# Gelu values stored four blocks at a time, in room taken from the descriptor scratch

**Profile.** One profiled execution on the slowest core, in us unless ns is written; L12 is line 12 of the kernel. 1 busy time (PEld: TensorE's weight loads), 2 busy tenths in 40 slices (PEclk: granted clock), 3 DMA queues, 4 the chain that ended last, 5 costly groups with the idle time before them and its releaser, 6 DMA issues.

```text
span 1424.1 us, 22569 instructions
## 1 busy us (share of the span) xinstructions
PE 1396.8 (98%) x8225; PEld 1227.4 (86%) x8225; DVE 1204.0 (85%) x2671; ACT 586.9 (41%) x888; POOL 774.1 (54%) x541
## 2 busy tenths in 40 slices
PE   8999999999999999999999999999999999999998
PEld 4888877788899999999999999788888888888886
DVE  5787869767899979999996797888888888898987
ACT  4433144633434434555554443443433333333333
POOL 0230100014569996655657855487876776777760
PEclk9999999999999999999999999999999999999999
DMA  9872333225369998899999979999999999999993
GB/s 376 308 276 90 119 134 102 61 74 165 98 209 330 322 318 283 297 392 388 382 404 387 396 295 359 399 413 416 418 416 369 390 410 402 407 403 406 414 401 152
DMA packets 165061, 440.82 MB, mean 310 GB/s; under 512 B 14832, under 2 KB 63728, under 8 KB 164976
## 3 DMA queue, kind: packets, MB, share of 16 engines
q1 hardware_dynamic: 74048, 195.52, 37.2%
q0 software_dynamic: 51264, 186.67, 34.1%
q10 hardware_dynamic: 39664, 57.58, 10.8%
HBM read 398.40 MB, written 41.29 MB: 309 GB/s over the span
## 4 chain that ended last, share of the span: by engine, by line
PE 74%; DVE 10%; DMA 8%; ACT 3%; POOL 2%; issue 2%; SPq 1%; another core or an unknown queue 0%; ACTq 0%; DVEq 0%; POOLq 0%
PE ps L1979 23%; PE ps L1980 23%; PE ps L1981 23%; DMA blk_raw<-u_t 5%; DVE rows L1730 2%; PE ps L2386 1%; DMA rows<-u_nat,ids 1%; DVE ws_lo L1891 1%; DMA ada_w<-w_ada 1%; ACT ws_hi L1116 1%; PE ps L2325 1%; DMA rows<-u_nat,few_row_ids 1%; POOL rows L788 1%; PE ps L1996 1%; DVE one_plain L1855 0%
## 5 line engine op out<-in xcount | busy, mean ns | idle before, releaser
L1979 PE MATMUL ps<-vs_hi,coef_hi 128*128 128x512 f32 x768 | 299.0, 389 | 2.0 <-DVE coef_lo L1936 2.0
L1980 PE MATMUL ps<-vs_lo,coef_hi 128*128 128x512 f32 x768 | 298.8, 389 | 0.0
L1981 PE MATMUL ps<-vs_hi,coef_lo 128*128 128x512 f32 x768 | 298.8, 389 | 0.0
L1979 PE MATMUL ps<-hT_hi,ws_hi 128*128 128x320 f32 (+1 forms) x832 | 275.0, 331 | 3.6 <-DVE ws_lo L1891 2.3
L1981 PE MATMUL ps<-hT_hi,ws_lo 128*128 128x320 f32 (+1 forms) x832 | 269.9, 324 | 0.0
L1980 PE MATMUL ps<-hT_lo,ws_hi 128*128 128x320 f32 (+1 forms) x832 | 269.9, 324 | 0.0
L1730 DVE CUSTOM_DVE_ANT_0 rows<-rows,ps 128x1024 f32<-128x1024 f32 x192 | 226.4, 1215 | 26.5 <-DMA rows<-u_nat,ids 15.3
L823 POOL TENSOR_TENSOR vs_lo<-blk_raw,vs_hi 128x1024 fp32r<-128x1024 f32 x60 | 144.8, 2413 | 84.1 <-DVE coef_lo L1936 83.8
L788 POOL DMA_INDIRECT rows<-u_nat,ids x128 | 144.4, 1128 | 56.4 <-DVE sp_act L1730 26.7
L1170 ACT ACTIVATE vs_hi<-blk_raw 128x1024 fp32r<-128x1024 f32 x128 | 135.0, 1055 | 92.5 <-PE ps L1981 83.1
L1979 PEld LDWEIGHTS ps<-vs_hi,coef_hi 128*128 128x128 f32 x768 | 144.1, 188 | 32.8 <-DVE coef_lo L1936 2.8
(11 more groups left out here) (359 smaller groups left out, 2695.3 us busy)
## 6 DMA issues: line engine op xcount, KB each, us to landing
blk_raw<-u_t SPq DMA_DIRECT2D x128, 512.0 KB
blk_raw<-v_nat SPq DMA_DIRECT2D x128, 512.0 KB
g_dram<-g_buf ACTq DMA_DIRECT2D x124, 160.0 KB
grp_g<-g_dram ACTq DMA_DIRECT2D x31, 640.0 KB
w_dram<-w_stage SPq DMA_DIRECT2D x32, 512.0 KB
grp_w<-w_dram ACTq DMA_DIRECT2D x31, 512.0 KB
part_w<-w_ada POOLq DMA_DIRECT2D x24, 512.0 KB, 6.0
raw<-w_in SPq DMA_DIRECT2D x20, 512.0 KB, 6.2
```

The source lines that it names most:

```text
L1979: pe.matmul(o, lh, rh, start=start, stop=False, skip_group_check=True)
L1980: pe.matmul(o, lh, rl, start=False, stop=False, skip_group_check=True)
L1981: return pe.matmul(o, ll, rh, start=False, stop=stop, skip_group_check=True)
```

**Timings so far.**

- median of three runs: 1424.89 us (1422.2 to 1427.56)
- the profiled execution's span: 1424.1 us
- TensorE busy: 1396.8 us (98%), mean granted clock 0.999
- VectorE, GpSimd, ScalarE busy: 1204.0, 774.1, 586.9 us
- first to last gelu into the three buffers: 387.3 to 878.9 us
- stores of gelu values: 124 of 160 KB, 326 ns to issue one (median)
- TensorE's wait for the copies into the weight stage: 3.5 us in all, 5 times
- DMA: 440.82 MB, mean 310 GB/s

**Reference program.**

```python
def block(args):
    hx, idx, w = args                      # tokens, 128 expert numbers each, softmax weights
    ue = jnp.take(u, idx, axis=0)
    act = jnp.einsum('td,tkd->tk', hx, ue).astype(jnp.float32)
    coef = (w * jax.nn.gelu(act, approximate=False)).astype(h.dtype)
    ve = jnp.take(v, idx, axis=0)
    return jnp.einsum('tk,tkd->td', coef, ve)
```

**Change tried.** The descriptor scratch gets 4096 instead of 16384 bytes in each partition. In the room that falls free, from 4608 up to `base`, lie two buffers of four blocks' gelu values each; ScalarE stores a buffer when its fourth block is done, so there are 31 stores of 640 KB (5120 bytes in each partition). The wait for a buffer comes once in four blocks; the first blocks no longer wait for the part of SBUF that the old buffers shared with the raw weights. The loads of the last two groups wait for the store of their buffer.

```diff
-G_BUFS = 3
+G_BUFS = 2
...
+        free_at = 4096 + 512
...
-        g_buf = at("g_buf", rD + 8 * K, [G_BUFS, NU])
+        g_buf = at("g_buf", free_at, [G_BUFS, GRP, NU])
...
-                if b >= G_BUFS:
-
-                    act.wait_ge(g_out[b % G_BUFS], 16 * (b // G_BUFS))
-                else:
-                    act.wait_ge(split_lo, n_units - 1)
-                act.activation(g_buf[:, b % G_BUFS, :], ps[:, b % 2, 0:NU], ACT.Gelu).then_inc(gelu_done, 1)
-                act.wait_ge(gelu_done, b + 1)
-                act.dma_start(g_dram[:, b * NU:(b + 1) * NU], g_buf[:, b % G_BUFS, :]).then_inc(g_out[b % G_BUFS], 16)
+                g, k = divmod(b, GRP)
+                if g >= G_BUFS and k == 0:
+
+                    act.wait_ge(g_out[g % G_BUFS], 16 * (g // G_BUFS))
+                act.activation(g_buf[:, g % G_BUFS, k, :], ps[:, b % 2, 0:NU], ACT.Gelu).then_inc(gelu_done, 1)
+                if k == GRP - 1:
+                    act.wait_ge(gelu_done, b + 1)
+                    act.dma_start(g_dram[:, g * GRP * NU:(g + 1) * GRP * NU],
+                                  g_buf[:, g % G_BUFS, :, :].rearrange("p k n -> p (k n)")).then_inc(g_out[g % G_BUFS], 16)
...
-                    if g + BUFS == GROUPS_V - 1:
-                        for i in range(G_BUFS):
-                            act.wait_ge(g_out[i], 16 * len(range(i, EB - RES, G_BUFS)))
+                    if g + BUFS >= GROUPS_V - G_BUFS:
+                        i = (g + BUFS) % G_BUFS
+                        act.wait_ge(g_out[i], 16 * len(range(i, GROUPS_V, G_BUFS)))
                     load_group(g + BUFS)
...
-    nc = bacc.Bacc("TRN2", target_bir_lowering=False, num_devices=1)
+    nc = bacc.Bacc("TRN2", target_bir_lowering=False, num_devices=1,
+                   dynamic_dma_scratch_size=4096)
```

More of the change, by code:

```diff
@@ L345, in build @@
         tif = at("tif", rB + 10 * K, [2, PH, TOPK])
-        g_buf = at("g_buf", rD + 8 * K, [G_BUFS, NU])
+        g_buf = at("g_buf", free_at, [G_BUFS, GRP, NU])
+        assert free_at + 4 * G_BUFS * GRP * NU <= base
         row_at = (rH, rJ, rJ + 12 * K, rD + 12 * K, rC + 8 * K, rC + 12 * K, rJ + 8 * K, rE + 22 * K, rE + 26 * K)
```

**Outcome.** The edit hardly moved the run time (+0.40%).

The changed kernel took 1430.66 us (median of five runs, 1429.41 to 1432.66) beside 1423.74 us for the kernel before (1422.2 to 1427.56): a ratio of 1.0040, 95% interval 1.0024 to 1.0057. It is slower by 0.4%. The profiled execution spans 1428.8 us at a mean granted clock of 0.997.

A forecast was written before the change was run, and what follows sets the result against it. TensorE was taken to bound the gelu stage, with 0.6% as the ceiling. 3 us off and 1 us back for bursts made about 2 us, giving a predicted 1422.5 us, range 1414 to 1433.

The forecast's parts named there:

- What bounds the stage: Stage making the gelu values, 387 to 885 us: TensorE bounds it, idle for only 9.15 us from 450 to 900 us.
- a gain of at most 0.6%: Ceiling in the gelu stage: whatever better stores give back must come out of TensorE's 9.15 idle us.
- The gain of 3 us: Gelu stage: fewer store issues and gelu waits on ScalarE shorten TensorE's waits for weight-stage copies and some late expert blocks.
- The 1 us for the bursts: Gelu stage: 640 KB stores on busy DMA engines may now and then hold back an expert block; 1 us given back.
- the sign of the sum: Whole change: 3 us off and 1 us back for bursts, about 2 us faster.
- busy throughout: DMA engines in the gelu stage: claimed always busy, at shares of 1.02 and 1.03, while the bytes stay the same.
- The smaller scratch: GpSimd's 320 gathers, 953 ns in the middle for `v` rows: expected to still hold at most nine row buffers under way.
- The way to 1463 us: Last stage: scratch fails to hold the gathers, each takes 1981 ns; about 1463 us; slower by over 0.5% had chance 0.19.
- a third of 132 us: Last stage, if the scratch fails: 128 slower gathers add 132 us to GpSimd, a third of which reaches TensorE.
- The 30 us given back: ScalarE's queue: 93 of 124 stores go, at 326 ns an issue; most was expected to end as idle time.

**Why the prediction was wrong.**

The main cause of the measured loss, 0.33% (12 runs, interval 0.17 to 0.48%), is that the gelu values leave in stores of 640 KB, above all in the late part of the first pass. With everything else of the change kept and each block stored by itself, the ratio to the kernel before was 0.9996 (0.9981 to 1.0011); with each block stored by itself only from block 88 on, the kernel took 1426.03 us, a ratio of 1.0002 (0.9986 to 1.0017). By which path a large store costs time is argued, not shown.

- **What bounds the stage.** The prediction took TensorE, idle for only 9.15 us from 450 to 900 us, as the bound, and a gain of at most 0.6%. That held; it also means that little hides a late expert block. It named no ceiling for the loss.
- **The gain of 3 us.** It was to come from ScalarE, freed of 93 issues and of the waits for the gelu. ScalarE was freed, but no gain was seen: with the 22 early stores kept large and the late ones single, 66 of the 93 issues are gone, and the ratio is 1.0002 (0.9986 to 1.0017). TensorE's wait for the copies into the weight stage, from which the gain was to come, was 3.5 us before and 3.8 after in the profiled executions, but it was 0.4 us in one of the kernel before with the smaller scratch alone and was absent in another of the changed kernel. One trace's 3.5 us was no measure of what could be won.
- **The 1 us for the bursts.** This is the step that failed: the term was mis-sized, and with it the sign of the sum. The prediction saw that a burst may hold back an expert block, and then priced it at 1 us without a row. Net of any gain the large stores cost 4.2 us (medians of 12 and 23 runs) to 6.9 us (five of each). The sum also had no term for TensorE's clock, which it read as 1.00: the mean granted clock was 0.9965 in the runs of the changed kernel and 0.9979 in those of before, by an estimate from these two figures 2.0 us of 1425. (The DMA engines, "busy throughout", had shares of 1.02 and 1.03 in the three stretches from 600 to 750 us and of 0.89 and 0.95 in the others.)
- **How a burst costs.** In the profiled execution of the changed kernel a store of 640 KB was followed by a load of 11.88 us, a wait of TensorE of 2.60 us, and a granted clock of 0.72 over the 6 us from 798 us on; block 104 was 5.7 us late, block 100 2.3 us. That fits the prediction's "may hold back an expert block", but it does not show it: the same load took 10.55 us with each block stored by itself and 9.46 us in another execution of the changed kernel, and a wait of 2.0 us at the same place with the same fall of the clock stands in an execution with stores of 160 KB. Whether large stores make such late blocks more frequent, or cost in another way, stays open.
- **Where it acts.** The prediction spread the bursts over the whole stage. It is the part from block 93 to 110 that has the least room: without the spreads (`spread`, TensorE's scatter of the weights) between the blocks, gelus follow one another in pairs every 7 us (block 96 at 771.0, 98 at 778.0 and 100 at 785.0 us before), while from block 52 to 64 a pair took 9 us (577.2 to 586.1, 594.1 to 603.1), and the DMA share is 1.02 from 760 to 830 us. That this is why the late stores matter is argued. With only the late stores large the ratio was 1.0015 (0.9999 to 1.0032); the share of the early stores is open.
- **The smaller scratch.** It was expected to hold the gathers, and it does: on the kernel before, alone, it gave a ratio of 0.9998, and the gathers of `v` rows took 953 ns in the middle as before. The way to 1463 us that was named as the strongest did not come; the loss came by another.
- **The sums.** The working gives other figures than those stated: 2 us off 1424.89 is 1422.9, not 1422.5, and a third of 132 us on top of 1424.89 is about 1469, not 1463. Neither changes the outcome.
- **Packets.** That larger pieces relieve the DMA engines was not claimed, and they don't here: a third fewer packets on ScalarE's queue left its share at 10.4% of the span, 10.8% before.

**What to carry to other kernels.**

Larger stores are not a gain by themselves. Here stores of 640 KB moved the same bytes as stores of 160 KB, left the queue's share of the DMA engines at 10.4% beside 10.8%, and made the kernel slower by 4.2 us; handing over each block as it came to be, late in the pass, took the loss away. Price such a burst by the tightest stretch (here two blocks every 7 us, with the DMA share at 1.02), not by its share of all bytes, and count what TensorE's clock may lose after a wait. The 30 us given back to an engine that is busy for 41% of the span brought nothing that the runs could show. And before a long load in one trace is called the cause, look at the same load in other executions: here it took 11.88 and 9.46 us with the large stores and 10.55 us with the small ones.

**What the runs showed that was not expected.**

The kernel before varies by 10 us from one execution to the next (1421.74 to 1431.91 in 29 runs), and so does the changed one; a longer time goes with a lower mean granted clock (1421.42 us at 1.000, 1429.98 us at 0.996). Five runs of each gave a loss of 6.9 us between the medians, twelve beside 23 gave 4.2. A late block can cost in two ways, by the wait and by the clock behind it: the slice from 798 us on has a granted clock of 0.72 after a wait of 2.60 us in the changed kernel, and after one of 2.0 us in the kernel before with the smaller scratch alone. In the profiled execution of the changed kernel that spans 1424.0 us, with 1.6 us as its longest such wait, the granted clock reads 1.00 from 560 to 1100 us.
